# Two-layer trunk on one core: a PSUM bank of its own for the seventh tile, a third of the row squares on VectorE, a later spread of the first norm, and the first latent sums one key tile later

## The chip, the core and the metric

The kernel runs on 1 NeuronCore of one Trainium2 chip. The metric is the device time of one execution in microseconds (us), lower is better. The kernel before takes 821.0 us (median of 3 runs, 820.56 to 821.66).

## What is computed

A decoder trunk of 2 layers over 272 tokens (16 meta tokens ahead of 256) of width 1024, in float32. What matters here is the start of a layer:

```python
h = rms_norm(r, norm_mix_pre[layer])
proj = h @ w_in[layer]
(q_lat, kv_lat, k_pe, dq, dk, dv, g_a, g_b) = jnp.split(proj, SPLIT_POINTS, axis=-1)
c_q = rms_norm(q_lat, mla_q_norm[layer])     # 384 wide
c_kv = rms_norm(kv_lat, mla_kv_norm[layer])  # 256 wide
```

Latent attention and differential attention follow, then gates, an output projection and a SwiGLU, each with norms. rms_norm divides every token by the root of the mean of its squares.

## The kernel before, in words

**Products.** Activations lie transposed, features on partitions and tokens along the free dimension (`h_hi`, `h_lo` and so on, 128 x 272). Each float32 operand is split in a rounded high part and a remainder, and a product is three matmuls: high by high, low by high, high by low (lines 1189 to 1191 in `block`). A *tile* is 128 output features: 8 chunks of 128 input features by 3 matmuls, 24 in all, summed in one PSUM bank. Weights come in *slots* of 128 x 1024: SyncE loads `w_raw` (line 330), ScalarE makes `w_hi` (`split`, line 387), VectorE makes `w_lo` (`split`, line 758), and a tile waits for its slot's `w_lo` (`slot_ready`).

**Order.** Five engine programs are written out by hand and meet at semaphores. Layer 0 starts with tiles 0 to 5, the latents (`lat`: three query, two key-value, one of 96 columns for the rotary key), then 6 to 9 (`dq`), 10 to 13 (`dk`), then `uq`, `dv`, `ukv` in turns. Tiles 0 to 3 run side by side over the first chunks (`start_tiles`), the others one after another (`tile`).

**Banks.** `Plan` gives each tile of these stages the bank among 0 to 5 (`BANKS + EXTRA`) whose last tile is the oldest. The tile then waits until that one has been read out (`bank_free`, `emptied`: a count of `tile_free` for VectorE). So tile 6, the seventh, takes bank 0 and waits for VectorE's read-out of tile 0. Banks 6 and 7 hold the small results of the norms.

**The first norm.** The norm's factor is not multiplied into `h` but into the results when they are read out of PSUM, so tiles can start before it is known. For layer 0 the squares are summed over token rows: `x_tok` arrives by DMA in three groups of rows (128, 128 and 16 tokens, `KEYS`), ScalarE squares and sums each (line 453), takes the root (line 455), VectorE the reciprocal (`recip`, line 766), TensorE spreads it over all partitions with three transposes into bank 7 (`first_spread`, line 1258, called inside tile 5 ahead of chunk 4 by `first_norm`), and VectorE copies it to `rstd_h` (line 771). Only then VectorE reads out tile 0 (line 776, `evac`), and with each following latent tile it takes turns between the read-out, a `w_lo` of a slot and `lat_lo` (line 894).

**The latent norms.** GpSimd adds up the squares of the latents; TensorE sums them over partitions by multiplying with a column of ones (`norm_sums`, line 1271): NQ into bank 7, NKV into bank 6, both after tile 9, `dq` 3. ScalarE takes the roots (line 408) and VectorE the reciprocals (line 766).

**VectorE at `dq`.** It waits for GpSimd's sum of the rotary key (`rope_done`), makes slot 12's `w_lo`, and then reads out tile 6 in two operations (lines 929 and 776).

**Filler.** `keep_clock` (line 1297) issues small matmuls of 128 x 128 whose result nobody reads, 40 at the start and 10 and 28 around each norm at a layer's middle and end (`post_norm`).

Of the kernel before, what the change touches and what calls it, by code (L numbers as in the profile page):

```python
# [45 lines left out]
SLOT = 8 * P  # L46
RING, RAW, AHEAD, BANKS = 8, 4, 6, 4
EXTRA = 2
HI_AHEAD = AHEAD + 1

CH = [(0, 16), (16, 144), (144, 272)]

KEYS = [(0, 128), (128, 256), (256, 272)]
# [23 lines left out]
PRE_MIX, NQ, NKV, NDIFF, POST_MIX, PRE_FFN, POST_FFN = range(NORMS)  # L77
# [34 lines left out]
class Plan:  # L112
# [3 lines left out]
    def __init__(self):  # L116
        self.slot, self.tile, self.name_of = {}, {}, []
        self.slot_done, self.tile_done = [], []
        done = 0
        for l in range(DEPTH):  # L120
            order = [(n, i) for n in ("lat", "dq", "dk") for i in range(len(ends_of(l, n)))] + TURNS
            order += [(n, i) for n in ("gate", "oa", "ob", "out", "gu", "down") for i in range(len(ends_of(l, n)))]
            for name, i in order:
                self.slot[l, name, i] = len(self.slot_done)
                for _ in range(ends_of(l, name)[i]):
                    done += 1
                    self.tile[l, name, sum(self.name_of[t] == (l, name) for t in range(len(self.name_of)))] = len(self.tile_done)
                    self.name_of.append((l, name))
                    self.tile_done.append(done)
                if ends_of(l, name)[i] == 0:  # L130
                    done += 1
                self.slot_done.append(done)
        self.slots = len(self.slot_done)


        self.emptied, counts = [], {}
        for t, (l, name) in enumerate(self.name_of):
            by = "act" if name == "uq" and t - self.tile[l, name, 0] >= 2 else "dve"
            counts[by] = counts.get(by, 0) + 1
            self.emptied.append((by, counts[by]))  # L140

        self.bank, self.before = [], []
        last = {}
        for t, (l, name) in enumerate(self.name_of):
            i = t - self.tile[l, name, 0]
            if name == "gu":
                b = i if i < BANKS + EXTRA else i % BANKS
            else:
                wide = name in ("lat", "dq", "dk", "uq", "dv") or name == "ukv" and i < MLA_HEADS // 2
                b = min(range(BANKS + EXTRA if wide else BANKS), key=lambda b: last.get(b, -1))  # L150
            self.bank.append(b)
            self.before.append(last.get(b))
            last[b] = t


        self.sq0, self.add0, self.sq_place, self.sq_free = {}, {}, {}, {}
        s = a = 0
        users = []
        for l in range(DEPTH):
            for k in range(NORMS):  # L160
                if k in CHUNKS and (l or k != PRE_MIX):
                    K = l * NORMS + k
                    self.sq0[K], self.add0[K] = s, a
                    for c in range(1, CHUNKS[k]):
                        last = c == CHUNKS[k] - 1 and K in PE_ADDS
                        a += not last
                        self.sq_place[K, c] = len(users) % 2
                        self.sq_free[K, c] = users[-2] if len(users) >= 2 else None
                        users.append(("sum", K) if last else ("add", a))
                    s += CHUNKS[k]  # L170


def build_trunk(nc: bass.Bass, xT, x_rows, first_weights, weights, lam_in, consts, gain_rows, out):
    f32, f32r, bf16 = mybir.dt.float32, mybir.dt.float32r, mybir.dt.bfloat16
    ALU, ACT, AX = mybir.AluOpType, mybir.ActivationFunctionType, mybir.AxisListType
    plan = Plan()
    ctx = ExitStack()
    with ctx:
# [81 lines left out]
        x_sum = small[:, 56:59]  # L260
# [8 lines left out]
        rows_in, row_squared = sem("rows_in"), sem("row_squared")  # L269
# [38 lines left out]
        def emptied(engine, t, more=0):  # L308
            by, count = plan.emptied[t]
            engine.wait_ge(act_free if by == "act" else tile_free, count + more)  # L310
# [65 lines left out]
        def _(act):  # L376
# [71 lines left out]
            split(FIRST + 1)  # L448
            split(FIRST + 2)
            act.wait_ge(rows_in, 32)  # L450
            for c, (a, b) in enumerate(KEYS):
                n = b - a
                act.activation(x_sq[0:n, c, :], x_tok[0:n, c, :], ACT.Square, accum_out=x_sum[0:n, c:c + 1]).then_inc(row_squared, 1)
            act.wait_ge(row_squared, len(KEYS))
            act.activation(std[0][:, 0:len(KEYS)], x_sum, ACT.Sqrt, bias=eps, scale=1.0 / D_MODEL).then_inc(norm_std, 1)
            for l in range(DEPTH):
                t0, K0 = T0(l), NORMS * l
# [282 lines left out]
        def _(dve):  # L740
# [10 lines left out]
            def split(n, i=None, per=0):  # L751

                if n >= plan.slots:
                    return
                u = 0 if i is None else per * i

                dve.wait_ge(hi_ready, n + 1 + u)
                dve.tensor_tensor(w_lo[:, n % RING, :], w_raw[:, n % RAW, :], w_hi[:, n % RING, :].bitcast(f32),  # L758
                                  ALU.subtract).then_inc(lo_ready, 1)

            def recip(K, t0, heads=1):
                n = heads * len(token_chunks(t0))
                dve.wait_ge(norm_std, K + 1)
                if K >= 2:
                    dve.wait_ge(norm_bc, K - 1)
                dve.reciprocal(rec[K % 2][:, 0:n], std[K % 2][:, 0:n]).then_inc(norm_rec, 1)
# [73 lines left out]
            split(FIRST)  # L840
            split(FIRST + 1)
            split(FIRST + 2)
            recip(PRE_MIX, 0)
            take(PRE_MIX, 7, rstd_h, 0)
            def lambda_sums():
# [329 lines left out]
        def _(pe):  # L1175
# [99 lines left out]
            def norm_sums(K, bank, t0):  # L1275

                k = K % NORMS
                pe.wait_ge(sq_added, plan.add0[K] + CHUNKS[k] - 1 - (K in PE_ADDS))

                before = K - 1 if k == NKV else K  # L1280
                if before > 0:
                    pe.wait_ge(norm_ready, before)
                parts = [acc[:, K % 2, :]] + ([sq[:, plan.sq_place[K, CHUNKS[k] - 1], :]] if K in PE_ADDS else [])
                sums(t0, bank, 0, parts, last_ready=lambda: pe.wait_ge(sq_ready, plan.sq0[K] + CHUNKS[k]))
# [21 lines left out]
            def norm_spread(K, bank, t0):  # L1306
                pe.wait_ge(norm_rec, K + 1)
                spread(K, bank, t0)
# [3 lines left out]
            for l in range(DEPTH):  # L1312
# [9 lines left out]
                else:  # L1322
                    first_tiles([(TL("lat") + q, S("lat") + q, *((late, t0) if q < QC else (full, 0))) for q in range(BANKS)],
                                (h_hi, h_lo, KC * 2 * l))
                first_norm = {4: first_spread} if l == 0 else {0: lambda: norm_sums(K0 + PRE_MIX, 7, 0), 4: lambda: norm_spread(K0 + PRE_MIX, 7, 0)}
                for i in range(4, 6):
                    slot_ready(S("lat") + i)
                    tile(TL("lat") + i, S("lat") + i, 0, P if i < 5 else HW, full, 0, inside=first_norm if i == (4 if l else 5) else None)
# [5 lines left out]
                for st, src, c0 in (("dq", late, t0), ("dk", full, 0)):  # L1334
                    for i in range(4):
                        slot_ready(S(st) + i)
                        tile(TL(st) + i, S(st) + i, 0, P, src, c0, inside={6: latent_spreads} if (st, i) == ("dk", 3) else None)
                        if st == "dq" and i == 3:
                            norm_sums(K0 + NQ, 7, t0)
                            norm_sums(K0 + NKV, 6, 0)  # L1340

                pe.wait_ge(lat_ready_lo, 5 * (l + 1))
# [368 lines left out]
```

## Time and profile before

| | |
|---|---|
| runs | 820.56, 821.00, 821.66 us |
| the profiled execution | 821.11 us, of it span of the instructions 819.3 us |
| mean granted TensorE clock | 0.997 of full |
| TensorE (PE) busy | 809.9 us, 99% |
| VectorE (DVE) busy | 584.8 us, 71% |
| ScalarE (ACT) busy | 460.0 us, 56% |
| GpSimd (POOL) busy | 122.7 us, 15% |
| chain that ended last | PE 94% |

Times in the views count from the span's start. PE is TensorE's matmuls; one that is pipelined has its modelled end after the start of the next, so a step is read from start to start. In a timeline row the bracket at the end is the idle time ahead of the row and what ended it.

### The profile page before, as it was taken

Reading aid. Unit: us, or ns where it says so; the run is one execution under the profiler, and the core shown is the slowest. Engines: PE = TensorE matmul, PEld = TensorE weight load, DVE = VectorE, ACT = ScalarE, POOL = GpSimd, SP = SyncE. Lnnn points to the kernel's source line nnn. Section 1 sums busy time; section 2 is a strip of 40 time slices with the busy share of each in tenths; the row PEclk is TensorE's granted clock in tenths of the full one; section 3 lists DMA queues with packets and bytes.
Section 4 is the critical chain, followed back from the end, with each engine's and each line's share of the span. In section 5 each row is a group of like instructions: output and inputs, shape, how many; then the busy total and the mean of one; then the engine's idle time right before and its main releaser. Section 6 shows DMA issues by size and latency. Waiting matters only on the chain.

```text
span 819.3 us, 17027 instructions
## 1 busy us (share of the span) xinstructions
PE 809.9 (99%) x6410; PEld 787.0 (96%) x6410; DVE 584.8 (71%) x982; ACT 460.0 (56%) x761; POOL 122.7 (15%) x126
## 2 busy tenths in 40 slices
PE   9899999999999999999999999999999999999997
PEld 9899899999999999999999999899999999999885
DVE  6799786578688667666668997866787877676432
ACT  6747655575566444445556567566665754544431
POOL 0221100005332111101113202000144111111000
PEclk9999999999999999999999999999999999999999
DMA  9667323336437555446653575233462666556521
GB/s 337 229 204 246 104 88 100 97 94 202 144 108 244 164 180 179 117 150 182 187 188 87 197 250 161 79 105 102 139 216 84 208 219 192 182 178 191 194 101 52
DMA packets 38811, 132.71 MB, mean 162 GB/s; under 512 B 4304, under 2 KB 4688, under 8 KB 38624
## 3 DMA queue, kind: packets, MB, share of 16 engines
q1 hardware_dynamic: 38752, 131.88, 50.5%
q8 instruction: 42, 0.69, 0.3%
q14 instruction: 17, 0.14, 0.1%
HBM read 130.82 MB, written 1.05 MB: 161 GB/s over the span
## 4 chain that ended last, share of the span: by engine, by line
PE 94%; DMA 1%; ACT 1%; DVE 1%; SPq 1%; issue 0%; DVEq 0%
PE bank L1189 24%; PE bank L1191 23%; PE bank L1190 23%; PE bank L1223 4%; PE bank L1575 3%; PE bank L1577 3%; PE bank L1576 2%; PE bank L1214 2%; PE bank L1446 2%; PE bank L1417 1%; DMA x_tok<-x_rows 1%; PE bank L1461 1%; PE bank L1271 1%; PE bank L1462 1%; PE bank L1419 1%; PE bank L1290 1%
## 5 line engine op out<-in xcount | busy, mean ns | idle before, releaser
L758 DVE TENSOR_TENSOR w_lo<-w_raw,w_hi 128x1024 fp32r<-128x1024 f32 x248 | 337.6, 1364 | 38.4 <-ACT w_hi L387 35.2
L1189 PE MATMUL bank<-h_hi,w_hi 128*128 128x272 f32 (+2 forms) x1216 | 353.7, 291 | 0.0
L1191 PE MATMUL bank<-h_hi,w_lo 128*128 128x272 f32 (+2 forms) x1216 | 348.2, 286 | 0.0
L1190 PE MATMUL bank<-h_lo,w_hi 128*128 128x272 f32 (+2 forms) x1216 | 347.3, 286 | 0.0
L387 ACT ACTIVATE w_hi<-w_raw 128x1024 fp32r<-128x1024 f32 x248 | 261.1, 1056 | 114.7 <-PE bank L1191 52.8
L1189 PEld LDWEIGHTS bank<-h_hi,w_hi 128*128 128x128 f32 (+1 forms) x1216 | 229.7, 189 | 0.9
L1191 PEld LDWEIGHTS bank<-h_hi,w_lo 128*128 128x128 f32 (+1 forms) x1216 | 229.5, 189 | 0.0
L1190 PEld LDWEIGHTS bank<-h_lo,w_hi 128*128 128x128 f32 (+1 forms) x1216 | 229.4, 189 | 0.0
L727 POOL TENSOR_TENSOR pbuf<-sbuf,ubuf 128x272 f32<-128x272 f32 (+1 forms) x44 | 38.4, 873 | 205.5 <-DVE ubuf L1123 204.0
L675 POOL TENSOR_TENSOR acc<-acc,sq 128x272 f32<-128x272 f32 (+1 forms) x45 | 47.2, 1050 | 124.1 <-ACT sq L400 124.1
L1123 DVE TENSOR_TENSOR ubuf<-bank,rstd_h 128x272 f32<-128x272 f32 (+1 forms) x44 | 19.0, 431 | 45.2 <-PE bank L1191 45.2
L1191 PE MATMUL bank<-ff_hi,w_lo 128*128 128x272 f32 x176 | 50.8, 289 | 0.0
L1189 PE MATMUL bank<-ff_hi,w_hi 128*128 128x272 f32 x176 | 50.7, 288 | 0.0
L1190 PE MATMUL bank<-ff_lo,w_hi 128*128 128x272 f32 x176 | 50.5, 287 | 0.0
L624 ACT ACTIVATE sbuf<-gbuf 128x272 f32<-128x272 f32 (+1 forms) x44 | 18.8, 426 | 52.3 <-DVE gbuf L1123 52.1
L516 ACT ACTIVATE e_t<-bank,small 128x272 f32<-128x272 f32 x64 | 30.0, 477 | 30.2 <-DVE small L984 18.4
L715 POOL TENSOR_TENSOR gates<-gates 128x272 f32<-128x272 f32 (+1 forms) x16 | 15.7, 1006 | 198.8 <-DVE gates L776 198.8
L1575 PE MATMUL bank<-w_hi,ff_hi 128*128 128x512 f32 x88 | 35.0, 398 | 0.0
L1576 PE MATMUL bank<-w_lo,ff_hi 128*128 128x512 f32 x88 | 34.7, 395 | 0.0
L1577 PE MATMUL bank<-w_hi,ff_lo 128*128 128x512 f32 x88 | 34.7, 394 | 0.0
L1189 PEld LDWEIGHTS bank<-ff_hi,w_hi 128*128 128x128 f32 x176 | 33.2, 189 | 0.0
L1190 PEld LDWEIGHTS bank<-ff_lo,w_hi 128*128 128x128 f32 x176 | 33.2, 188 | 0.0
(223 smaller groups left out, 1248.0 us busy)
## 6 DMA issues: line engine op xcount, KB each, us to landing
w_raw<-weights SPq DMA_DIRECT2D x216, 512.0 KB, 4.0
w_raw<-weights SPq DMA_DIRECT2D x16, 384.0 KB, 3.5
w_raw<-weights SPq DMA_DIRECT2D x16, 320.0 KB, 2.9
w_first<-first_weights SPq DMA_DIRECT2D x4, 256.0 KB, 4.5
w_first<-first_weights SPq DMA_DIRECT2D x2, 512.0 KB, 6.8
x_tok<-x_rows SPq DMA_DIRECT2D x1, 1024.0 KB, 10.4
out_tokens<-o_tok SPq DMA_DIRECT2D x4, 256.0 KB, 2.1
x_sb<-x_t SPq DMA_DIRECT2D x3, 272.0 KB, 5.5
```

What stands on the lines that cost most here:

```text
L387: act.activation(w_hi[:, n % RING, :], w_raw[:, n % RAW, :], ACT.Copy).then_inc(hi_ready, 1)
L516: last = act.activation(e_t[:, e, a:b], ps[bank][:, a:b], ACT.Exp, bias=mx[u % 2][:, s + part:s + part + 1], scale=scale, accum_out=sm[u % ...
L675: pool.tensor_tensor(acc[:, K % 2, t0:], acc[:, K % 2, t0:], sq[:, plan.sq_place[K, c], t0:], ALU.add).then_inc(sq_added, 1)
L727: pool.tensor_tensor(pbuf[:, j % 2, t0:], sbuf_[:, j % 2, t0:], ubuf[:, j % 2, t0:], ALU.mult).then_inc(ff_prod, 1)
L758: dve.tensor_tensor(w_lo[:, n % RING, :], w_raw[:, n % RAW, :], w_hi[:, n % RING, :].bitcast(f32), ALU.subtract).then_inc(lo_ready, 1)
L1189: pe.matmul(dst, wh, hi, start=first, stop=False)
L1190: pe.matmul(dst, wh, lo, start=False, stop=False)
L1191: return pe.matmul(dst, wl, hi, start=False, stop=last)
L1223: pe.matmul(ps[bank_of(t)][:, t0:TOK], w[:, n % RING, k * P:(k + 1) * P], src[k][0], start=k == 0 and q == 0, stop=False)
L1575: pe.matmul(dst, x_hi, wh, start=k == 0, stop=False)
L1576: pe.matmul(dst, x_hi, wl, start=False, stop=False)
L1577: return pe.matmul(dst, x_lo, wh, start=False, stop=k == FC - 1)
```

## The change

Five edits, all in layer 0's start except that the bank numbers of layer 0 shift:

1. `Plan` puts tile 6 into bank 6, which nothing has used for a tile. It waits for no read-out. Tiles 7 to 12 take the banks of the tile seven places back instead of six, all later tiles up to the gates one bank further round.
2. ScalarE squares token groups 0 and 2 only. VectorE squares group 1 with a multiply and sums it with a reduce, ahead of its reciprocal; the reduce waits for the multiply.
3. The spread of the first norm goes from ahead of chunk 4 to ahead of chunk 7 of tile 5.
4. In layer 0 the sums NQ and NKV go from after tile 9 (`dq` 3) to after tile 10 (`dk` 0). Layer 1 keeps its place.
5. Between NQ and NKV TensorE waits until tile 6 has been read out of bank 6 (`emptied(pe, SEVENTH)`).

```diff
--- before.py
+++ after.py
@@ -46,6 +46,7 @@
 SLOT = 8 * P
 RING, RAW, AHEAD, BANKS = 8, 4, 6, 4
 EXTRA = 2
+SEVENTH = 6
 HI_AHEAD = AHEAD + 1
 
 CH = [(0, 16), (16, 144), (144, 272)]
@@ -143,7 +144,9 @@
         last = {}
         for t, (l, name) in enumerate(self.name_of):
             i = t - self.tile[l, name, 0]
-            if name == "gu":
+            if t == SEVENTH:
+                b = BANKS + EXTRA
+            elif name == "gu":
                 b = i if i < BANKS + EXTRA else i % BANKS
             else:
                 wide = name in ("lat", "dq", "dk", "uq", "dv") or name == "ukv" and i < MLA_HEADS // 2
@@ -448,8 +451,8 @@
             split(FIRST + 1)
             split(FIRST + 2)
             act.wait_ge(rows_in, 32)
-            for c, (a, b) in enumerate(KEYS):
-                n = b - a
+            for c in (0, 2):
+                n = KEYS[c][1] - KEYS[c][0]
                 act.activation(x_sq[0:n, c, :], x_tok[0:n, c, :], ACT.Square, accum_out=x_sum[0:n, c:c + 1]).then_inc(row_squared, 1)
             act.wait_ge(row_squared, len(KEYS))
             act.activation(std[0][:, 0:len(KEYS)], x_sum, ACT.Sqrt, bias=eps, scale=1.0 / D_MODEL).then_inc(norm_std, 1)
@@ -840,6 +843,9 @@
             split(FIRST)
             split(FIRST + 1)
             split(FIRST + 2)
+            dve.wait_ge(rows_in, 32)
+            after(step(dve.tensor_tensor(x_sq[:, 1, :], x_tok[:, 1, :], x_tok[:, 1, :], ALU.mult)))
+            dve.reduce_sum(x_sum[:, 1:2], x_sq[:, 1, :], AX.X).then_inc(row_squared, 1)
             recip(PRE_MIX, 0)
             take(PRE_MIX, 7, rstd_h, 0)
             def lambda_sums():
@@ -1322,7 +1328,7 @@
                 else:
                     first_tiles([(TL("lat") + q, S("lat") + q, *((late, t0) if q < QC else (full, 0))) for q in range(BANKS)],
                                 (h_hi, h_lo, KC * 2 * l))
-                first_norm = {4: first_spread} if l == 0 else {0: lambda: norm_sums(K0 + PRE_MIX, 7, 0), 4: lambda: norm_spread(K0 + PRE_MIX, 7, 0)}
+                first_norm = {7: first_spread} if l == 0 else {0: lambda: norm_sums(K0 + PRE_MIX, 7, 0), 4: lambda: norm_spread(K0 + PRE_MIX, 7, 0)}
                 for i in range(4, 6):
                     slot_ready(S("lat") + i)
                     tile(TL("lat") + i, S("lat") + i, 0, P if i < 5 else HW, full, 0, inside=first_norm if i == (4 if l else 5) else None)
@@ -1335,8 +1341,10 @@
                     for i in range(4):
                         slot_ready(S(st) + i)
                         tile(TL(st) + i, S(st) + i, 0, P, src, c0, inside={6: latent_spreads} if (st, i) == ("dk", 3) else None)
-                        if st == "dq" and i == 3:
+                        if (st, i) == (("dq", 3) if l else ("dk", 0)):
                             norm_sums(K0 + NQ, 7, t0)
+                            if l == 0:
+                                emptied(pe, SEVENTH)
                             norm_sums(K0 + NKV, 6, 0)
 
                 pe.wait_ge(lat_ready_lo, 5 * (l + 1))
```

TensorE at the spread of the first norm (`cst,small`), before; a row of 96 columns belongs to tile 5, one of 128 to tile 6:

```order
L1190 MATMUL bank<-h_lo,w_hi 96x272
L1191 MATMUL bank<-h_hi,w_lo 96x272
L1258 MATMUL bank<-cst,small 128x128 [waits norm_rec,id_in]
L1258 MATMUL bank<-cst,small 128x128 x2
L1189 MATMUL bank<-h_hi,w_hi 96x272
L1190 MATMUL bank<-h_lo,w_hi 96x272
L1191 MATMUL bank<-h_hi,w_lo 96x272
L1189 MATMUL bank<-h_hi,w_hi 96x272
L1190 MATMUL bank<-h_lo,w_hi 96x272
L1191 MATMUL bank<-h_hi,w_lo 96x272
```

and now:

```order
L1196 MATMUL bank<-h_lo,w_hi 96x272
L1197 MATMUL bank<-h_hi,w_lo 96x272
L1264 MATMUL bank<-cst,small 128x128 [waits norm_rec,id_in]
L1264 MATMUL bank<-cst,small 128x128 x2
L1195 MATMUL bank<-h_hi,w_hi 96x272
L1196 MATMUL bank<-h_lo,w_hi 96x272
L1197 MATMUL bank<-h_hi,w_lo 96x272
L1195 MATMUL bank<-h_hi,w_hi 128x272 [waits lo_ready]
L1196 MATMUL bank<-h_lo,w_hi 128x272
L1197 MATMUL bank<-h_hi,w_lo 128x272
L1195 MATMUL bank<-h_hi,w_hi 128x272
```

Nine matmuls of tile 5 that came behind the spread now come ahead of it, and tile 6 begins three matmuls after it with no wait for `tile_free`.

TensorE at the latent sums (`small,acc`, three matmuls each for NQ and for NKV), before, between tiles 9 and 10:

```order
L1191 MATMUL bank<-h_hi,w_lo 128x272
L1271 MATMUL bank<-small,acc 128x1 [waits norm_ready,sq_added]
L1271 MATMUL bank<-small,acc 128x1 x2
L1271 MATMUL bank<-small,acc 128x1 [waits norm_ready,sq_added]
L1271 MATMUL bank<-small,acc 128x1 x2
L1189 MATMUL bank<-h_hi,w_hi 128x272 [waits tile_free,lo_ready]
```

and now, between tiles 10 and 11:

```order
L1197 MATMUL bank<-h_hi,w_lo 128x272
L1277 MATMUL bank<-small,acc 128x1 [waits norm_ready,sq_added]
L1277 MATMUL bank<-small,acc 128x1 x2
L1277 MATMUL bank<-small,acc 128x1 [waits norm_ready,sq_added,tile_free]
L1277 MATMUL bank<-small,acc 128x1 x2
L1195 MATMUL bank<-h_hi,w_hi 128x272 [waits tile_free,lo_ready]
```

The first row of NKV has a third wait, on `tile_free`, which VectorE raises when it has read out tile 6.

VectorE from the last of the first slots to the read-out of tile 0, before:

```order
L758 TENSOR_TENSOR w_lo<-w_raw,w_hi 128x1024 [waits hi_ready] x3
L766 RECIPROCAL small<-small 128x3 [waits norm_std]
L771 COPY rstd_h<-bank 128x272 [waits norm_bc]
L776 TENSOR_TENSOR lat<-bank,rstd_h 128x272 [waits pe_done,norm_ready]
```

and now:

```order
L761 TENSOR_TENSOR w_lo<-w_raw,w_hi 128x1024 [waits hi_ready] x3
L847 TENSOR_TENSOR x_sq<-x_tok 128x1024 [waits rows_in]
L848 TENSOR_REDUCE small<-x_sq 128x1 [waits dve_step]
L769 RECIPROCAL small<-small 128x3 [waits norm_std]
L774 COPY rstd_h<-bank 128x272 [waits norm_bc]
L779 TENSOR_TENSOR lat<-bank,rstd_h 128x272 [waits pe_done,norm_ready]
```

Two rows are new, ahead of the reciprocal; everything behind them stands as it did.

## Rows read from the trace of the kernel before

**Rows 1.** Page, part 1: busy time, share of the span and instructions.

```profile
span 819.3 us, 17027 instructions
...
PE 809.9 (99%) x6410; PEld 787.0 (96%) x6410; DVE 584.8 (71%) x982; ACT 460.0 (56%) x761; POOL 122.7 (15%) x126
```

**Rows 2.** Waits of TensorE: line, releaser, total us, times, longest.

```profile
PE bank L1258 <- DVE small L766: 2.1, 1, 2.1
```

**Rows 3.** Timeline of TensorE, 21.9 to 25.3 us: start, duration, then the operation.

```profile
21.99 0.29 PE L1191 MATMUL bank<-h_hi,w_lo 128*96 128x272 f32 x1
24.38 0.51 PE L1258 MATMUL bank<-cst,small 128*128 128x128 f32 x3 [2.10 <-DVE small L766]
24.64 0.37 PE L1189 MATMUL bank<-h_hi,w_hi 128*96 128x272 f32 x1
24.85 0.29 PE L1190 MATMUL bank<-h_lo,w_hi 128*96 128x272 f32 x1
...
25.23 0.29 PE L1190 MATMUL bank<-h_lo,w_hi 128*96 128x272 f32 x1
```

**Rows 4.** Timeline of ScalarE, 20 to 24 us and 46 to 47 us.

```profile
20.46 1.06 ACT L453 ACTIVATE x_sq<-x_tok 128x1024 f32<-128x1024 f32 x1 [3.28 <-DMA x_tok<-x_rows]
...
22.56 1.04 ACT L453 ACTIVATE x_sq<-x_tok 16x1024 f32<-16x1024 f32 x1
...
23.72 0.30 ACT L455 ACTIVATE small<-small 128x3 f32<-128x3 f32 x1
...
46.81 0.40 ACT L408 ACTIVATE small<-bank,small 128x3 f32<-128x3 f32 x2
```

**Rows 5.** Windows: length, busy time of five engines, TensorE clock, DMA share, GB/s.

```profile
25.00:26.00 1.00, 1.00 (x10) 1.00 (x9) 0.81 (x2) 0.12 (x1) 0.00 (x0) 0.84 0.91 361
26.00:27.00 1.00, 1.00 (x6) 1.00 (x6) 0.57 (x2) 1.00 (x3) 0.00 (x0) 0.50 0.24 94
```

**Rows 6.** Timeline of VectorE, 24 to 43 us.

```profile
24.05 0.18 DVE L766 RECIPROCAL small<-small 128x3 f32<-128x3 f32 x1 [5.62 <-ACT small L455]
...
27.20 1.22 DVE L758 TENSOR_TENSOR w_lo<-w_raw,w_hi 128x1024 fp32r<-128x1024 f32 x1
28.33 0.50 DVE L894 SCALAR_TENSOR_TENSOR lat_lo<-lat,x_sb,lat_hi 128x272 fp32r<-128x272 f32 x1
...
30.47 1.01 DVE L894 SCALAR_TENSOR_TENSOR lat_lo<-lat,x_sb,lat_hi 128x272 fp32r<-128x272 f32 x1
...
40.92 1.23 DVE L758 TENSOR_TENSOR w_lo<-w_raw,w_hi 128x1024 fp32r<-128x1024 f32 x1 [0.93 <-POOL dv_t L684]
...
42.54 0.43 DVE L776 TENSOR_TENSOR dqk_t<-bank,rcos_d 128x272 f32<-128x272 f32 x1
```

**Rows 7.** Timeline of TensorE, 26.6 to 41.2 us.

```profile
26.66 0.43 PE L1189 MATMUL bank<-h_hi,w_hi 128*128 128x272 f32 x1
26.89 0.43 PE L1190 MATMUL bank<-h_lo,w_hi 128*128 128x272 f32 x1
...
39.85 1.40 PE L1271 MATMUL bank<-small,acc 128*128 128x1 f32 x12
41.11 0.37 PE L1189 MATMUL bank<-h_hi,w_hi 128*128 128x272 f32 x1
```

**Rows 8.** Groups of VectorE by form: busy us, mean ns of one, idle before.

```profile
L758 DVE TENSOR_TENSOR w_lo<-w_raw,w_hi 128x1024 fp32r<-128x1024 f32 x248 | 337.6, 1364 | 38.4 <-ACT w_hi L387 35.2 <-POOL dv_t L684 1.9
L978 DVE TENSOR_REDUCE small<-bank 128x1 f32<-128x272 f32 x32 | 14.0, 439 | 11.6 <-PE bank L1422 11.3
...
L979 DVE TENSOR_REDUCE small<-bank 128x1 f32<-128x144 f32 x32 | 9.5, 298 | 0.0
```

**Rows 9.** Timeline of TensorE at 422 us, and the window there as in Rows 5.

```profile
422.43 0.83 PE L1271 MATMUL bank<-small,sq 128*128 128x1 f32 x6
423.12 0.72 PE L1297 MATMUL bank<-identb 128*128 128x128 bf16 x10
...
422.00:423.00 1.00, 1.00 (x10) 0.99 (x10) 0.44 (x1) 0.38 (x1) 0.00 (x0) 1.00 0.81 258
```

## The prediction

> **What bounds the kernel now.** The page's first part comes first: TensorE is busy for 809.9 of the span's 819.3 us [rows 1]. So the kernel ends earlier only if TensorE waits less, works faster, or does less. The change removes none of its matmuls; it can only take away waits and slow stretches. The second view is TensorE's waits. Its longest is for VectorE's reciprocal ahead of the first spread, 2.10 us [rows 2], and no other part of the program that the change touches has one. In the timeline the wait ends at 24.38, and the matmul before it started at 21.99 [rows 3]. The third view is the granted clock by windows: its mean is 0.84 in the microsecond from 25, so it fell at about 25.7, and it is 0.50 in the next, 1.2 GHz in place of 2.4 [rows 5]. That is 1.3 us after TensorE has resumed work. The timeline shows the price: matmuls start 0.23 us apart [rows 7] where three of them took 0.38 before, 0.126 each [rows 3].
>
> How long the slow stretch lasts comes from tiles 7 to 9. They end when the latent sums start, at 39.85 [rows 7]. A tile of 24 matmuls at 0.126 is 3.02 us, so tile 7 started at 39.85 - 9.06 = 30.79. Tile 6 started at 26.66, so it took 4.13 in place of 3.02. The 2.02 us from the first matmul behind the spread, 24.64, to tile 6 [rows 3, 7] hold 12 matmuls, which need 1.60 at full clock (the first takes 0.21, the others 0.126). The slow clock cost 1.11 + 0.42 = 1.5 us.
>
> What the change can reach is therefore 2.10 + 1.5 = 3.6 us. The profiled execution took 821.1 us, its span 819.3 and 1.8 around it, and the median of the runs is 821.0, so the sum can be made against either.
>
> **Squares on VectorE.** ScalarE's squares start at 20.46, when the rows have landed, the first takes 1.06, the third starts at 22.56 and the root at 23.72, 1.16 later [rows 4]. Without the second, ScalarE would be through at 20.46 + 1.06 + 1.16 = 22.68. VectorE's pair has no row. The multiply has the size of a `w_lo`, 1.22 us where nothing disturbs it [rows 6], 1.36 in the mean [rows 8]. The reduce of 1024 columns I work out from two smaller ones: 439 ns for 272 columns and 298 for 144 [rows 8] make 1.10 ns a column, so 298 + 880 x 1.10 = 1.27 us. With 0.05 between them the pair ends at 20.46 + 2.54 = 23.00, behind ScalarE. The root, and all that follows it, comes 0.72 earlier. Bounds: ScalarE's own end allows 1.04 at most, and a pair half a microsecond longer leaves 0.2. I take 0.7, since both prices come from the same engine and the same or larger sizes. VectorE itself stood idle for 5.62 us up to the reciprocal at 24.05 [rows 6], from 18.4 on, so the pair delays nothing of its own.
>
> **Spread ahead of chunk 7.** TensorE does nine more matmuls first, 9 x 0.126 = 1.13 us, and gets there at 21.99 + 0.13 + 1.13 = 23.25; the last is busy until 23.41. The spread starts at 24.38 - 0.72 = 23.66. The wait is 0.25 us in place of 2.10. I count no fall of the clock behind a wait this short.
>
> **Tile 6 in bank 6.** Three matmuls remain behind the spread, so tile 6 starts at 23.66 + 0.26 + 0.21 + 2 x 0.126 = 24.38, in place of 26.66. Without the bank of its own it would wait here for the read-out of tile 0. Tile 7 could start at 24.38 + 3.02 = 27.40. It needs its weights' low part, slot 7, which VectorE finishes at 27.20 + 1.22 = 28.42 before [rows 6] and now 0.72 earlier, 27.70. TensorE followed the end of the reciprocal, 24.05 + 0.18, by 0.15 [rows 3, 6]. Tile 7 starts at 27.85: a new wait of 0.4 us, and 0.08 because the first matmul behind a wait takes 0.21. The slots behind it I count at nothing: TensorE waited for none of them before, and this wait holds it back already. Tiles 7 to 10 end at 27.85 + 0.08 + 12.08 = 40.01.
>
> **Latent sums behind tile 10.** NQ and NKV together take 41.11 - 39.85 = 1.26 us [rows 7], half each. NQ ends at 40.64. Moving them costs nothing downstream: their readers are ScalarE's roots, taken at 46.81 behind `w_hi` operations [rows 4]. But NKV goes into bank 6 and now waits for the read-out of tile 6. That read-out ended at 42.54 + 0.43 = 42.97 before [rows 6]. VectorE works from the first norm to here almost without a pause, with one wait of 0.93 for GpSimd, itself part of the same chain [rows 6], so it comes earlier only by the 0.72: 42.25. TensorE can go on at 42.40. **It stands still for 42.40 - 40.64 = 1.76 us**, a wait as good as the one removed. What is queued behind it is the whole program.
>
> **Sum.** Tile 11 started at 41.11 + 0.08 + 3.02 = 44.21 before. Now it starts at 42.40 + 0.63 = 43.03, and its first matmul costs 0.08 more: 1.1 us gained. By parts: 1.85 from the spread and 1.5 from the clock, less 0.5 at tile 7, less 1.76 at NKV. Since the NKV wait swallows whatever TensorE gains ahead of it, the result hangs on VectorE's chain alone, microsecond for microsecond: between 0.6 and 1.4 us for the bounds above. Behind tile 11 all engines follow as before, and the shifted banks ask for a read-out at the same distance of six tiles. That gives 821.1 - 1.1 = 820.0 us.
>
> **A rule of the skill.** In the trace a wait of 2.10 us was followed by the half clock. The Trainium skill (TensorE: Matmul & The Clock Gate, section Why this matters for your kernels) warns only of gaps between bursts that are longer than this one. By that rule the new wait would be harmless; the trace has already shown a gap of that order that was not.
>
> **Rivals.** First, *the clock falls again* behind the NKV wait. For it: from 40.01 to 43.03 TensorE does only sums of one column and waits, 3.0 us, where the stretch that was punished was 2.10 us. Against: the idle part is 1.76, shorter. At 422 us sums of one column ran for 1.3 us with the clock at 1.00, but there filler matmuls follow at once [rows 9]; here there are none. The price is the one seen, 1.5 us: 820.0 + 1.5 = 821.5 us, slightly slower than before. It decides from the point at which this stretch counts like the old one.
>
> Second, *VectorE's chain tightens*. One `lat_lo` took 1.01 us and its like 0.50 [rows 6]; there are two such long ones and a `w_lo` stretched by 0.2. If the shift lets them run clear of other work, up to 1.2 us go out of the chain, and so out of the NKV wait: 820.0 - 1.2 = 818.8 us. Against it: what they run beside is triggered by the same chain and moves with it.
>
> Third, *the pair on VectorE is slow*. If multiply and reduce take 1.1 us more than I reckon, some 3.6 in all, the root comes at 24.1, later than before. The spread's wait is then 1.35 and NKV's read-out comes 0.4 later than it did: the gain of 1.1 becomes 0.0, with two gaps on TensorE after each of which the clock can fall. With one fall that is 821.1 + 1.5 = 822.6 us. It decides from a pair longer than 3.2 us. Against it: ScalarE and the DMA are the only others at work then, and the mean over 248 operations of the multiply's size is 1.36 [rows 8], and the reduce would have to take twice its price.
>
> **How the numbers follow.** A measurement of this kernel can tell about 0.2%, 1.64 us, from no change: under 819.4 is faster, over 822.6 slower. Chances: my forecast of 820.0 us 0.45; the clock falls again, 821.5 us, 0.33; the tighter chain, 818.8, 0.13; the slow pair or worse, 822.6 and over, 0.09. The likeliest is 820.0, and its own range is 819.7 to 820.5. The range to give reaches over the second case: 819.2 to 822.0. Faster by over 0.2%: the tighter chain and a little of the first case, 0.17. Slower by over 0.2%: half of the slow pair and a little of the second case, 0.08. Within: 0.75.
>
> **What would show it.** Right: the wait for the reciprocal at the first spread falls to about 0.25 us; the clock stays at 1.00 from 25 to 29 us; tile 7 starts near 27.8 behind a short wait for `w_lo`; TensorE's waits show a line of the sums (`small,acc`) for VectorE's `dqk_t` of about 1.8 us ending near 42.4. The clock behind that, from 42 to 47 us, tells the first case from the second. Wrong: no wait at NKV, or the multiply and the reduce far from 1.22 and 1.27; and if the span changes by much more than tile 11's start does, the cause lies in a later stage, which I take to be untouched.

## The result, and the profile after

The changed kernel takes 821.96 us (median of 22 runs, 819.84 to 823.78) against 820.54 for the kernel before, measured beside it in 22 runs (the 821.0 of the first table came from three). The ratio is 1.002, 95% interval 1.0014 to 1.0026: **slower by 1.4 us**, where 820.0 and a gain were forecast. The profiled execution took 822.38 us, 820.6 of it span.

The waits of TensorE in it, laid out as in [rows 2]:

```profile
PE bank L1277 <- DVE dqk_t L779: 1.6, 1, 1.6
PE bank L1303 <- DVE identb L824: 1.1, 1, 1.1
PE bank L1264 <- DVE small L769: 0.3, 1, 0.3
PE bank L1245 <- ACT w_hi L434: 0.2, 1, 0.2
PE bank L1454 <- DVE e_t L1012: 0.2, 1, 0.2
PE bank L1195 <- DVE w_lo L761: 0.2, 1, 0.2
```

The wait at the first spread is 0.3 us in place of 2.1, and the wait for `w_lo` at tile 7 is there with 0.2. At the head stands the forecast one: the NKV sums (line 1277) wait 1.6 us for VectorE's read-out `dqk_t` of tile 6. Where they stand in the timeline of TensorE, to be read against [rows 3, 7]:

```profile
23.96 0.29 PE L1197 MATMUL bank<-h_hi,w_lo 128*96 128x272 f32 x1
24.55 0.51 PE L1264 MATMUL bank<-cst,small 128*128 128x128 f32 x3 [0.30 <-DVE small L769]
24.82 0.37 PE L1195 MATMUL bank<-h_hi,w_hi 128*96 128x272 f32 x1
...
28.65 0.39 PE L1195 MATMUL bank<-h_hi,w_hi 128*128 128x272 f32 x1 [0.19 <-DVE w_lo L761]
...
40.85 0.72 PE L1277 MATMUL bank<-small,acc 128*128 128x1 f32 x6
43.21 0.90 PE L1277 MATMUL bank<-small,acc 128*128 128x1 f32 x6 [1.63 <-DVE dqk_t L779]
43.97 0.58 PE L1195 MATMUL bank<-h_hi,w_hi 128*128 128x272 f32 x1
44.35 0.43 PE L1196 MATMUL bank<-h_lo,w_hi 128*128 128x272 f32 x1
44.58 0.43 PE L1197 MATMUL bank<-h_hi,w_lo 128*128 128x272 f32 x1
```

In this execution the token rows landed at 21.38 us, not at 20.46 as in [rows 4], so everything here stands 0.92 later for a reason that is not the change's. VectorE's timeline, with the two new operations, and the read-out of tile 6 that ends the wait:

```profile
21.38 1.23 DVE L847 TENSOR_TENSOR x_sq<-x_tok 128x1024 f32<-128x1024 f32 x1 [2.18 <-DMA x_tok<-x_rows]
22.64 1.22 DVE L848 TENSOR_REDUCE small<-x_sq 128x1 f32<-128x1024 f32 x1
24.23 0.18 DVE L769 RECIPROCAL small<-small 128x3 f32<-128x3 f32 x1 [0.36 <-ACT small L458]
...
42.73 0.43 DVE L779 TENSOR_TENSOR dqk_t<-bank,rcos_d 128x272 f32<-128x272 f32 x1
```

Multiply 1.23, reduce 1.22. From the landing to the reciprocal it is 24.23 - 21.38 = 2.85 us, before it was 24.05 - 20.46 = 3.59 [rows 4, 6]: 0.74 earlier, where 0.72 was forecast. Tile 11 starts at 43.97 - 21.38 = 22.59 us after the landing; the forecast, 43.03 - 20.46, was 22.57. So up to tile 11 each step of the sum came in within 0.2 us. The windows, laid out as in [rows 5], show what follows:

```profile
25.00:26.00 1.00, 1.00 (x10) 1.00 (x9) 0.87 (x2) 0.14 (x1) 0.57 (x3) 1.00 1.02 410
42.00:43.00 1.00, 0.00 (x0) 0.00 (x0) 0.97 (x3) 0.40 (x1) 0.09 (x1) 1.00 0.00 0
43.00:44.00 1.00, 0.79 (x7) 0.79 (x7) 1.00 (x2) 0.66 (x1) 0.00 (x0) 0.92 0.35 49
44.00:45.00 1.00, 1.00 (x5) 1.00 (x6) 1.00 (x4) 0.00 (x0) 0.00 (x0) 0.50 0.82 311
47.00:48.00 1.00, 1.00 (x9) 1.00 (x8) 1.00 (x2) 0.97 (x4) 0.00 (x0) 0.87 0.86 307
```

The clock is at 1.00 in the window from 25, where it fell before [rows 5]. Its mean is 0.92 in the window from 43, so it fell at 43.84, 0.6 us after TensorE went back to work; it stands at 0.50 and is back at 47.26 (a mean of 0.87), 3.4 us in all. Tile 11's matmuls start 0.23 apart, 44.35 to 44.58, in place of 0.126.

The runs tell what one profile cannot. Each run's mean granted clock is known to three digits. In this text a *slow stretch* is a stretch at half clock, and a run *at full clock* is one without it. With the 10 further runs of this same kernel below, there are 32. Their times stand in three clusters: five runs from 819.8 to 821.0 at a clock of 0.999, sixteen from 821.3 to 822.5 at 0.997 or 0.998, and eleven from 822.9 to 823.8 at 0.995 or 0.996. A stretch of 3.4 us at half clock lowers the mean of an 820 us span by 0.002. So the clusters fit runs with none, one and two such stretches. Of 100 runs of the kernel before that were measured beside the experiments, 73 have a clock of 0.998 or more (median 820.43) and 27 less (medians of 821.4 at 0.997 and 821.6 under it); the third digit leaves a few of them open. **The kernel before loses its clock in about one run of four, and the execution in [rows 5] was one of those; the changed kernel loses it in about five of six, in a third of its runs for twice as long.** The time of the stretch is known from profiles only, two of the changed kernel and one of the kernel before; for the other runs it is inferred from the mean.

### The profile page after: what moved, and what is told of

Its sections match the earlier page's. It is cut to its first block, busy times and chain, and to the rows that moved or that the text cites. A ratio compares the mean times of both kernels' runs of the same rounds, so it can differ in the third digit from the quotient of the medians.

```text
span 820.6 us, 17026 instructions
## 1 busy us (share of the span) xinstructions
PE 810.9 (99%) x6410; PEld 787.5 (96%) x6410; DVE 587.1 (72%) x984; ACT 458.3 (56%) x759; POOL 122.7 (15%) x126
## 4 chain that ended last, share of the span: by engine, by line
PE 92%; DVE 3%; DMA 1%; ACT 1%; SPq 1%; issue 1%; POOL 0%; DVEq 0%; POOLq 0%
PE bank L1195 23%; PE bank L1197 23%; PE bank L1196 23%; PE bank L1229 4%; PE bank L1583 3%; PE bank L1585 2%; PE bank L1584 2%; PE bank L1220 2%; PE bank L1454 2%; DMA x_tok<-x_rows 1%; PE bank L1425 1%; PE bank L1469 1%; PE bank L1277 1%; PE bank L1470 1%; PE bank L1427 1%
```

## The experiments

Theory A at the outset: TensorE's new wait at the NKV sums and the slow clock behind it take back the gain. Rival B: the loss lies behind tile 11, in the shifted banks or in the weights' supply. Rival C: VectorE's pair costs what it saves. Each kernel's edit is against the changed kernel unless said otherwise; "before" in the table is the kernel before, measured beside it.

| experiment | median, us | before | ratio, 95% interval |
|---|---|---|---|
| 1 filler at NKV | 820.20 | 820.66 | 0.9984 to 1.0002 |
| 2 NKV sums in bank 7 | 819.84 | 820.66 | 0.9982 to 1.0000 |
| 3 sums behind dk 1 | 819.82 | 820.66 | 0.9976 to 0.9994 |
| 4 squares only | 819.57 | 820.66 | 0.9975 to 0.9993 |
| 5 no squares | 822.47 | 820.64 | 1.0013 to 1.0030 |
| 6 sums behind dq 3 | 825.66 | 820.64 | 1.0049 to 1.0074 |
| 7 before, with filler | 820.61 | 820.64 | 0.9988 to 1.0005 |
| 8 changed kernel again | 821.64 | 820.59 | 1.0007 to 1.0025 |
| 9 bank and spread, ScalarE's squares | 820.41 | 820.64 | 0.9988 to 1.0005 |
| 10 as 3, GpSimd's addition at ukv 3 | 819.65 | 820.59 | 0.9979 to 0.9997 |
| 11 as 4, the same move | 818.96 | 820.59 | 0.9972 to 0.9990 |
| 12 as 10, addition behind ukv 7 | 818.35 | 820.48 | 0.9961 to 0.9984 |

**1. Filler matmuls in the wait.**

```diff
                             if l == 0:
+                                n, t = S("dk") + 1, TL("dk") + 1
+                                slot_ready(n)
+                                bank_free(t)
+                                for _ in range(14):
+                                    pe.matmul(ps[bank_of(t)][:, 0:TOK], w_hi[:, n % RING, 0:P], hh[:, 0, :], start=True, stop=True)
                                 emptied(pe, SEVENTH)
```

> The changed kernel with 14 matmuls of 272 columns (1.76 us) put between the NQ sums and the wait ahead of the NKV sums, into the bank that tile 11 overwrites. They do no useful work. Theory A (TensorE's clock falls behind the wait at the latent sums): the clock stays at 1.00 there, TensorE's wait goes to 0.2 us or less, nothing useful comes earlier, and yet the time falls by 1.6 us in runs that had one slow stretch and 3.2 where there were two: about 820.0 us, 0.5 us under the kernel before, mean clock 0.999 in all runs. Rival B (the loss sits behind tile 11, in the shifted banks or the weights' supply): the fillers take up the wait and change nothing, 822.0 us as the changed kernel.

820.20 us, all 11 runs at a mean clock of 0.998 or more. The windows of its profile where the changed kernel's clock was down:

```profile
42.00:43.00 1.00, 1.00 (x10) 1.00 (x10) 1.00 (x2) 0.62 (x1) 0.00 (x0) 1.00 0.70 66
43.00:44.00 1.00, 1.00 (x9) 1.00 (x9) 1.00 (x4) 0.00 (x0) 0.00 (x0) 1.00 0.84 328
44.00:45.00 1.00, 1.00 (x10) 1.00 (x9) 1.00 (x2) 0.00 (x0) 0.00 (x0) 1.00 0.84 197
```

TensorE does no useful work earlier than in the changed kernel, and the time is 1.8 us lower. The slow clock alone is what made the changed kernel lose: without it 820.20 stands beside 820.66, where the interval still holds "no change". Rival B falls: with banks shifted the same way this kernel is no slower than the one before.

**2. The NKV sums without the wait, in bank 7.** ScalarE takes both roots once both sums are done (that part of the edit is left out here).

```diff
                             if l == 0:
-                                emptied(pe, SEVENTH)
-                            norm_sums(K0 + NKV, 6, 0)
+                                norm_sums(K0 + NKV, 7, 0, 4)
+                            else:
+                                norm_sums(K0 + NKV, 6, 0)
```

> The changed kernel with the NKV sums of layer 0 in other columns of bank 7, so that nothing waits there for the read-out of tile 6; ScalarE takes both roots once both sums are done. Theory A: no wait of TensorE between tiles 10 and 11, no slow clock, so both the wait of 1.7 us and 1.6 to 3.2 us of slow clock go: 820.0 - 1.7 = 818.3 us, 2.2 under the kernel before, unless another wait opens behind tile 11. Rival B: at most the 1.7 us of the wait go, about 820.3 us.

**3. Both sums one tile later.**

```diff
-                        if (st, i) == (("dq", 3) if l else ("dk", 0)):
+                        if (st, i) == (("dq", 3) if l else ("dk", 1)):
```

> The changed kernel with both latent sums one more tile later, behind dk 1; the wait for the read-out of tile 6 stays in the program. TensorE gets there 3.0 us later, at about 43.7 us on the scale of the first trace, when the read-out (42.3) is done. Theory A: wait and slow clock both go, 818.3 us as with the sums in bank 7. If the later sums delay their readers, the roots at 46.8, nothing is lost before 47. Rival B: 820.3 us.

Both gave 819.8 us. The wait is gone in both profiles, and none of the 22 runs has a mean clock under 0.998, yet theory A's 818.3 was missed by 1.5 us. The waits of TensorE in the third experiment show where it went:

```profile
PE bank L1303 <- DVE identb L824: 1.1, 1, 1.1
PE bank L1245 <- ACT w_hi L434: 0.8, 1, 0.8
PE bank L1195 <- DVE dqk_t L779: 0.5, 1, 0.5
PE bank L1195 <- DVE gates L779: 0.3, 1, 0.3
PE bank L1454 <- DVE e_t L1012: 0.2, 1, 0.2
PE bank L1195 <- DVE w_lo L761: 0.2, 1, 0.2
```

The 0.8 us at line 1245 stands at 7.8 us, ahead of the landing of the token rows; it differs between executions (0.2 in the changed kernel's profile) and only shortens the wait at the spread. Two waits are new, for read-outs of `dqk_t` and `gates`. In TensorE's timeline they stand at 59 and 63 us, in a `dv` tile (its input is `h_hi`) and a `uq` tile (`lat_hi`):

```profile
59.27 0.36 PE L1195 MATMUL bank<-h_hi,w_hi 128*128 128x272 f32 x1 [0.47 <-DVE dqk_t L779]
...
62.85 0.37 PE L1195 MATMUL bank<-lat_hi,w_hi 128*128 128x272 f32 x1 [0.31 <-DVE gates L779]
```

These are the tiles whose bank VectorE has not yet read out. TensorE had run ahead of the read-outs, and they became the bound. Experiment 2's profile has the same two waits, 0.46 and 0.37 us.

**4. The squares alone, on the kernel before.** The diff is the third and fourth hunk of the change.

> The kernel before with nothing but the squares of one group of rows on VectorE. The root comes 0.7 us earlier, so the wait at the first spread is 1.4 us in place of 2.1. Theory A: if the clock still falls, 0.7 us under the kernel before, 819.8 us; if a wait of 1.4 is too short for that, 2.2 under it, 818.3 us. Rival C (the pair on VectorE costs what it saves): no change, 820.5 us.

819.57 us, and no run under a clock of 0.998. This one part gives as much as experiments 2 and 3 with all parts. It was forecast at 819.8 if the clock still fell and 818.3 if not; the clock stayed, and yet the time was nearer the first. Here too TensorE waits 0.36 us for `gates` at 62.9 us. The wait at the spread was 0.95 us in the profile, not the 1.4 forecast: TensorE had been held up for 0.7 us at 9 us in that execution. Rival C falls.

**A second theory, F.** VectorE's chain from the first reciprocal to the read-outs near 60 us is a floor: TensorE cannot go past it, however early it comes. A gain of TensorE ahead of it is worth only the slack that it had there, and only an earlier reciprocal or a shorter chain lowers the floor. The rival, S, is the prediction's sum: TensorE alone decides.

**5. ScalarE's squares again.** The third and fourth hunk undone.

> The changed kernel with all three groups of rows squared on ScalarE again; bank 6, the spread ahead of chunk 7 and the sums behind dk 0 stay. Theory (VectorE's chain from the first reciprocal on sets tile 11's start and all that follows): everything from the reciprocal on comes 0.7 us later, the wait at the spread is 1.0 us in place of 0.3, the wait at the NKV sums stays at 1.6 to 1.8, and the clock falls behind it as it does in the changed kernel: 822.0 + 0.7 = 822.7 us. Rival (the bank and the spread bring time whatever the squares do): no more than 821.3 us.

822.47 us, forecast 822.7, with the wait at the NKV sums again 1.64 us. The squares are worth 0.5 us against the 821.96 of the changed kernel and 0.8 against its 821.64 of experiment 8; experiment 9 against 3 gives 0.6.

**6. The sums back behind dq 3.**

> The changed kernel with the latent sums of layer 0 back behind dq 3. TensorE gets there 3.0 us earlier and waits for the same read-out of tile 6, so the wait grows from 1.6 to about 4.7 us and tile 11 starts 3.0 us later than in the changed kernel. Theory (the read-out of tile 6 ends the wait): 820.2 us, the changed kernel's runs without a slow clock, + 3.0 + one or two slow stretches of 1.6 us = 824.8 to 826.4 us. Rival (the wait was owed to the later place of the sums): no slower than the changed kernel, 822.0 us.

825.66 us, and all six runs at a mean clock of 0.995 or 0.996. The NKV row of its timeline has the forecast wait:

```profile
42.24 1.44 PE L1277 MATMUL bank<-small,acc 128*128 128x1 f32 x6 [4.65 <-DVE dqk_t L779]
```

So the move of the sums saved 3 us of a wait that the bank of its own had created.

**7. The kernel before with filler at its own wait.**

```diff
             def first_spread():
+                for _ in range(16):
+                    pe.matmul(ps[6][:, 0:TOK], w_hi[:, 5, 0:P], hh[:, 0, :], start=True, stop=True)
                 pe.wait_ge(id_in, 16)
```

> The kernel before with 16 matmuls of 272 columns ahead of the wait at the first spread; they do no useful work and keep TensorE at work there. Theory F (a floor by VectorE's read-outs around 60 us, and a kernel before whose clock falls in some of its runs only): all runs come at a mean clock of 0.998 or more and about 820.3 us, as those runs of the kernel before whose mean clock is that high; the runs of 821.5 and over are gone. Rival S (the sum of the prediction: every run of the kernel before loses 1.5 us to the slow clock and TensorE alone bounds it): 820.6 - 1.5 = 819.1 us.

820.61 us, all clocks at 0.998 or more, no run over 821.2. In its profile the fillers ran past the reciprocal's end (24.00): the spread starts 0.77 after it, not 0.15 as in [rows 3, 6], so some 0.6 us are the filler's own. Even with that taken off it is 820.0, not the rival's 819.1. All runs stand where the kernel before's runs at full clock stand, and the profile has the wait for `gates` of experiment 4, 0.37 us, at 63.60. This speaks for theory F; the scale behind experiment 12 gives it its size.

**8. The changed kernel again.**

> The changed kernel as it is, for another profile beside the others. Theory A: the wait of 1.6 us at the NKV sums is there in every execution, and what differs from one to the next is how much slow clock follows: none (820.2 us), one stretch of 3.4 us (821.6) or two (823.4).

821.64 us in 10 runs. The execution profiled took 823.55, with the wait at the NKV sums at 1.66 us and the clock at half for 6.8 us, two stretches in a row. The wait is the same 1.6 to 1.7 us in three profiles, whether no slow stretch follows (experiment 5's profile), one (the changed kernel's first profile) or two.

**9. Bank and spread with ScalarE's squares, sums behind dk 1.**

> Bank 6 for tile 6 and the spread ahead of chunk 7, with the squares on ScalarE as before and both latent sums behind dk 1, where they need not wait. TensorE gains 2 us or more on the kernel before up to tile 11 by the wait and the clock. Theory F (a floor by VectorE's read-outs): all of it goes into waits for read-outs around 60 us; the time is that of the same kernel with the squares shared, 819.8 us, + 0.7 us for the later reciprocal = 820.5 us, no gain on the kernel before's runs at full clock. Rival (the wait and the bank count by themselves): 819.8 us or less.

820.41 us, the kernel before within its interval. TensorE's waits for read-outs are again at 60 and 63.6 us (0.45 and 0.36). Bank 6 and the later spread bring nothing by themselves, and rival S falls. No run lost its clock, though the wait at the spread was 1.35 us in the profile.

**10. GpSimd's addition moved off VectorE's chain.** What makes the chain long is seen in experiment 3, first in GpSimd's timeline and then in VectorE's:

```profile
50.34 3.33 POOL L687 TENSOR_TENSOR dqk_t<-dqk_t,b_t 128x1088 f32<-128x1088 f32 x1 [8.74 <-DVE b_t L947]
```

```profile
50.04 1.23 DVE L761 TENSOR_TENSOR w_lo<-w_raw,w_hi 128x1024 fp32r<-128x1024 f32 x1
...
51.86 2.90 DVE L761 TENSOR_TENSOR w_lo<-w_raw,w_hi 128x1024 fp32r<-128x1024 f32 x1
...
55.38 1.21 DVE L761 TENSOR_TENSOR w_lo<-w_raw,w_hi 128x1024 fp32r<-128x1024 f32 x1
```

The `w_lo` at 51.86 takes 2.90 us beside the addition; its neighbours take 1.21 to 1.23. The Trainium skill (SBUF — State Buffer, section "SBUF: two separate sides") has GpSimd and a VectorE operation with two SBUF inputs take turns at one pair of ports, a whole instruction at a time. These rows agree: 51.86 + 2.90 is 54.76, and the addition ends at 53.67, 1.1 us before, which is about one undisturbed `w_lo`. The addition pays too: 3.33 us here, but 2.53 us in experiment 12, where it starts at 75.57, ahead of a `w_lo` at 75.93 that takes 3.25.

```diff
+                if l == 0:
+                    pool.wait_ge(pe_done, plan.tile_done[plan.tile[l, "ukv", 3]])
                 rope_add(l, 1, dqk[:, 0:4, t0:], rot["dq"][:, :, t0:])
```

> The changed kernel with the sums behind dk 1 (as in the third experiment), and GpSimd's addition for the rotated dq (3.3 us, beside which one w_lo of VectorE took 2.9 us in place of 1.2) moved back until TensorE has done ukv 3. Theory F (VectorE's chain up to the read-outs around 60 us is the floor): the chain is 1.7 us shorter at dk 1, both waits of TensorE for read-outs (0.5 and 0.3 us, with 0.1 us each for the matmul behind a wait) go, and the time is 819.8 - 0.9 = 818.9 us, if the addition does no new harm where it stands now. Rival (the waits around 60 us are a symptom, the floor is elsewhere, as in the weights' supply): 819.8 us, no change.

819.65 us, a miss. The waits near 60 us are gone, as forecast, but the addition now stands at 70.6 us and a new wait of 0.7 us, for the read-out of `kv_t`, has opened at 75 us.

**11. The same move on the squares alone.**

> The kernel before with the squares shared and the same move of GpSimd's addition. Here TensorE had one wait of 0.4 us for a read-out. Theory F: it goes, 819.6 - 0.4 = 819.1 us; the other experiment, which has bank 6 and the later spread as well, ends at or under this one, since without the floor TensorE's earlier start counts. Rival: 819.6 us.

818.96 us, forecast 819.1, no wait for a read-out left. The forecast that 10 would end at or under it was wrong, since 10 had TensorE early enough to meet the late read-out of `kv_t`.

**12. The addition behind the last ukv tile.** As 10 with `plan.tile[l, "ukv", 7]`.

> The tenth experiment's kernel (squares shared, bank 6, spread ahead of chunk 7, sums behind dk 1) with GpSimd's addition for dq moved once more, behind the last ukv tile, where its two others stand. In the tenth kernel the addition stretched VectorE's w_lo at 70 us and TensorE waited 0.7 us for a read-out of ukv at 75 us. ScalarE, which needs the additions for q, reached them at 87.0 us, 4 us after they were done, so 2.6 us more have room. Theory F (each wait of TensorE before 80 us is a late read-out by VectorE, and VectorE is late where GpSimd stands beside it): no wait for a read-out is left, and TensorE's start of tile 6, 0.7 us earlier than in the kernel with the squares alone, counts: 819.0 - 0.7 = 818.3 us. Rival (bank 6 and the later spread are worth nothing even then): 819.0 us or more.

**818.35 us, 2.1 under the kernel before** (ratio 0.9972) where 818.3 was forecast. It is 0.6 under experiment 11; the two were not measured beside each other, and their intervals overlap. Its waits:

```profile
PE bank L1305 <- DVE identb L826: 1.1, 1, 1.1
PE bank L1456 <- DVE e_t L1014: 0.2, 1, 0.2
PE bank L1197 <- DVE w_lo L763: 0.2, 1, 0.2
PE bank L1231 <- ACT h_hi L418: 0.2, 1, 0.2
```

No wait for a read-out is left. All parts of the change are in it, with the sums in a place where they need not wait and the floor lowered. Bank 6 and the spread ahead of chunk 7, worth nothing in experiment 9, seem to pay once the floor is out of their way, and the scale below bears that out.

**All profiles on one scale.** The traces hold a more exact measure than the medians. Take as a mark VectorE's first reduce of 16 x 16 behind the gates, here in the kernel before and in the changed one:

```profile
94.40 0.40 DVE L1032 TENSOR_REDUCE small<-bank 16x16 f32<-16x256 f32 x1
95.67 0.41 DVE L1038 TENSOR_REDUCE small<-bank 16x16 f32<-16x256 f32 x1
```

From the mark to the end of the span it is 724.8 to 725.0 us in all 14 profiles. So no edit and no shifted bank costs or gains anything behind the mark, and rival B has no room there. What differs lies ahead of the mark: the landing of the token rows, and the time from the landing to the mark. The table has the second, and beside it the time from the first reciprocal to VectorE's `tres` copy near 60 us, the length of its chain.

| profile | landing to mark, us | slow stretches | reciprocal to `tres`, us |
|---|---|---|---|
| kernel before | 73.94 | 1 | 35.29 |
| changed kernel, first profile | 74.29 | 1 | 35.29 |
| changed kernel, experiment 8 | 75.86 | 2 | 35.31 |
| 1 filler at NKV | 72.77 | 0 | 35.29 |
| 2, 3, 4 | 72.30, 72.29, 72.26 | 0 | 35.32, 35.38, 35.32 |
| 5 no squares | 73.54 | 0 | 35.30 |
| 6 sums behind dq 3 | 78.17 | 2 | 35.46 |
| 7 before, with filler | 73.65 | 0 | 35.91 |
| 9 bank and spread, ScalarE's squares | 73.04 | 0 | 35.33 |
| 10 | 72.30 | 0 | 33.63 |
| 11 | 71.67 | 0 | 33.62 |
| 12 | 70.99 | 0 | 33.64 |

Three things can be read from it. Experiments 2, 3 and 4 reach TensorE's work in different ways and end within 0.04 us of each other; 9, with the squares on ScalarE, is 0.75 later, the size of the later reciprocal. That is the floor. VectorE's chain is 35.3 to 35.5 us long whatever TensorE does ahead of it; only the filler of 7, which held up the spread, added its 0.6, and moving the addition took 1.7 off. And 12 is 0.68 under 11 on this scale, where 0.7 was forecast. One slow stretch costs the changed kernel 74.29 - 72.77 = 1.52 us and two cost 3.09. For the kernel before, the floor of its later reciprocal is 73.04 (experiment 9; experiment 7 less its 0.6 gives the same), so its slow stretch cost 0.90.

## Why the prediction was wrong, point by point

**Squares, spread, tile 6, tile 7, NKV wait.** These came as forecast, with sizes: reciprocal 0.74 earlier (0.72), wait at the spread 0.30 (0.25), at tile 7 0.2 (0.4), at NKV 1.63 (1.76), tile 11 at 22.59 us after the landing (22.57). On the scale of all profiles the forecast was 73.94 - 1.1 = 72.8 us from landing to mark, and experiment 1, whose clock stays, has 72.77. Two steps failed, and both are about the clock.

**The step that made the kernel slower is the clock behind the NKV wait.** The sum lets TensorE go on at full clock from 42.40 and puts a second fall at nothing. The clock fell there in 27 of 32 runs and cost 1.52 us in one profile and 3.09 in the other. The five runs that kept it have a median of 820.34, 0.3 from the forecast 820.0; the 22 runs of the result have 821.96. The prediction knew the case, priced it at 821.5 us and gave it 0.33, under the forecast's 0.45. Its argument against was that the idle part is shorter than the old one, 1.76 against 2.10. What the runs show is that a wait of 1.63 with sums of one column on either side is followed by the slow clock more often than one of 2.10 between full tiles; experiment 1 shows that full-width filler in the same place ends it. Which of the two, the narrow sums or the place in the program, makes the difference is not shown. The second stretch in a row was in no case of the prediction, and it makes the difference between 821.5 and the median of 821.96.

**The step that left no gain to lose is the 1.5 us of slow clock** credited to the change in the sum. It was read from one execution, and the prediction took it as every execution's. The clock fell in about 27 of 100 runs, so the median, 820.54, has none of it and there was nothing there to win back. Even in runs that had it the fall cost less than 1.5: their median of 821.5 against 820.43 is 1.1, and the profile says 0.90, since TensorE, had it kept its clock, would have waited at the floor near 60 us. Without the credit the sum's other terms, 1.85 - 0.5 - 1.76, come to a loss of 0.4 at tile 11. The floor takes that back and a little more: with the clock kept on both sides the change is worth 73.04 - 72.77 = 0.3 us by the profiles and 820.43 - 820.34 = 0.1 by the medians. Experiment 7 took the fall away from the kernel before and gained nothing on the median.

**The rule of longer gaps.** By the Trainium skill (TensorE: Matmul & The Clock Gate, section Why this matters for your kernels), which warns of gaps longer than either wait here, the clock would have stayed. The runs are against it, for the old wait in a quarter of them and for the new one in most.

**What the prediction called untouched** was the stage behind tile 11: "all engines follow as before". For this change that was so; the floor, 72.3 us from landing to mark, begins 0.5 beyond its 72.77, as experiments 2 and 3 found. The other rivals did not come: the stretched `lat_lo` of 1.01 us stayed as it was, and the pair on VectorE took 2.48 us.

## What to carry to other kernels

Before a slow stretch of the clock is counted as something a change can win, ask in how many runs it occurs: the mean clock of each run tells, one profile does not. When a wait is removed from an engine that is 99% busy, look for the next consumer of the same late chain. Here the reciprocal's lateness moved from the spread to a bank's read-out, and with that one avoided to read-outs 20 us later; of the parts, only the squares, which start the chain earlier, paid in every combination. Moving GpSimd's addition out of VectorE's way paid 1.3 us in experiment 12 and nothing in 10, where it only moved the wait to 75 us. And if TensorE must wait, full-width filler matmuls in that place kept the clock in every run of experiments 1 and 7; the time fell only where the clock had been lost in most runs. Last, look for a mark behind which all traces agree: measured from the landing to there, one profile told 0.1 us, where the 95% intervals reach some 0.7 us to either side.

## What the runs showed of the hardware that was not expected

- Half clock came for 3.4 us once, for 6.8 us in a row, or not at all, behind the same wait of 1.6 to 1.7 us in the same program. Its price was 1.4 us for the one and 3.3 for the other, going by the clusters of the changed kernel (medians 821.6 and 823.5 against 820.2 with filler), and 1.5 and 3.1 by the profiles.
- Behind waits of 0.95 to 1.35 us at the spread (the profiles of experiments 2, 4 and 9) none of 34 runs had a mean clock under 0.998.
- The landing of the 1024 KB of token rows varied between executions from 20.13 us (experiment 12) to 21.83 (experiment 2), and each later step moved with it. The spans of experiments 2 and 3 differ by 1.1 us, 819.1 and 818.0, their landings by 1.01 and their times from landing to mark by 0.01. Much of the spread of some 1 us within a kernel's runs at full clock may come from there; that was seen in 14 profiles, and was not tested by itself.
- Why the low clock follows a given execution and not the next is not settled by these runs.
